# Border between a batch's two cores moved from token 1280 to 1312, keys and values of the first core up to 1344, eight weight slots on the first core

**Profiler page.** One profiled execution on the slowest core, in us unless ns is written; L12 is line 12 of the kernel. 1 busy time (PEld: TensorE's weight loads), 2 busy tenths in 40 slices (PEclk: granted clock), 3 DMA queues, 4 the chain that ended last, 5 costly groups with the idle time before them and its releaser, 6 DMA issues.

```text
span 3446.6 us, 51293 instructions; the slowest of 8 cores (3272.5 to 3446.6 us)
## 1 busy us (share of the span) xinstructions
PE 3312.8 (96%) x19909; PEld 1772.5 (51%) x19909; DVE 1086.3 (32%) x1946; ACT 561.2 (16%) x1034; POOL 273.6 (8%) x521
## 2 busy tenths in 40 slices
PE   4999999999987999999999999999999999999997
PEld 1444444444445544444444436777755566666654
DVE  3412121212254322121202063345654222122175
ACT  3000000000122100000000032346642000000032
POOL 0000000000000000000000000000001101101110
PEclk9999999999998999999999999999999999999998
DMA  6544444444365444444544434444446665566674
GB/s 157 86 74 75 79 80 74 74 80 79 62 136 134 87 73 81 79 74 74 80 78 75 74 65 87 74 82 89 89 80 132 108 101 103 99 102 103 99 141 122
DMA packets 109683, 313.66 MB, mean 91 GB/s; under 512 B 18240, under 2 KB 31488, under 8 KB 109312
## 3 DMA queue, kind: packets, MB, share of 16 engines
q0 software_dynamic: 74560, 270.70, 46.8%
q1 hardware_dynamic: 34880, 39.60, 3.9%
HBM read 569.36 MB, written 11.57 MB: 169 GB/s over the span
## 4 chain that ended last, share of the span: by engine, by line
PE 91%; DVE 4%; DMA 2%; issue 1%; SPq 1%; ACT 1%; DVEq 0%; POOL 0%; ACTq 0%; POOLq 0%
PE bank L427 49%; PE bank L448 23%; PE bank L538 6%; PE bank L530 4%; PE bank L653 2%; PE bank L678 2%; PE bank L579 1%; PE bank L488 1%; PE bank L555 1%; DVE t1acc_l L921 1%; SPq L1280 1%; DVE X_l L933 1%; PE bank L478 1%; DMA W_l<-wg 1%; DVE H_l L979 1%
## 5 line engine op out<-in xcount | busy, mean ns | idle before, releaser
L448 PE MATMUL bank<-A_l,W_l 128*128 128x512 bf16 (+1 forms) x4224 | 844.1, 361 | 6.7 <-DVE H_l L979 6.2
L448 PEld LDWEIGHTS bank<-A_l,W_l 128*128 128x128 bf16 x4224 | 411.3, 98 | 437.0 <-issue 19.7
L427 PE MATMUL bank<-X_l,W_l 128*128 128x512 bf16 x2816 | 623.6, 383 | 8.6 <-DVE X_l L933 6.3
L427 PE MATMUL bank<-SX_l,W_l 128*128 128x512 bf16 x2816 | 608.8, 379 | 0.0
L979 DVE SCALAR_TENSOR_TENSOR H_l<-bank,H_l 128x512 f32<-128x512 f32 (+1 forms) x576 | 371.9, 646 | 408.1 <-PE bank L448 405.2
L959 DVE TENSOR_TENSOR A_l<-bank,t1silu_l 128x512 bf16<-128x512 f32 x176 | 121.7, 691 | 1079.2 <-PE bank L427 1079.2
L427 PEld LDWEIGHTS bank<-X_l,W_l 128*128 128x128 bf16 x2816 | 276.5, 98 | 356.4 <-issue 30.3
L427 PE MATMUL bank<-Y_l,W_l 128*128 128x384 bf16 x2816 | 459.1, 326 | 0.4 <-DVE Y_l L933 0.4
L427 PEld LDWEIGHTS bank<-SX_l,W_l 128*128 128x128 bf16 x2816 | 275.5, 98 | 332.0
L427 PEld LDWEIGHTS bank<-Y_l,W_l 128*128 128x128 bf16 x2816 | 275.4, 98 | 183.2 <-issue 1.5
L755 ACT ACTIVATE t1silu_l<-bank 128x512 f32<-128x512 f32 x176 | 105.1, 597 | 1576.6 <-PE bank L427 1576.5
(11 more groups left out here) (104 smaller groups left out, 1609.4 us busy)
## 6 DMA issues: line engine op xcount, KB each, us to landing
W_l<-gu POOLq DMA_DIRECT2D x264, 512.0 KB, 5.6
W_l<-dn POOLq DMA_DIRECT2D x132, 512.0 KB, 5.7
W_l<-wi POOLq DMA_DIRECT2D x62, 512.0 KB, 5.9
H_l<-xT SPq DMA_DIRECT2D x16, 1024.0 KB, 18.0
W_l<-wg POOLq DMA_DIRECT2D x26, 576.0 KB, 6.5
W_l<-wo POOLq DMA_DIRECT2D x26, 512.0 KB, 7.0
out<-H_l SPq DMA_DIRECT2D x8, 768.0 KB, 3.7
B_l<-s_fr SPq DMA_DIRECT2D x8, 384.0 KB, 8.5
```

The source lines that it names most:

```text
L427: ins = nc.tensor.matmul(bank[b0 + half][:, 0:w], lhsT=wt[:, c * 128:(c + 1) * 128], rhs=XN[ph][:, c, a:a + w], start=c == 0, stop=c == 15)
L448: ins = nc.tensor.matmul(bk[:, 0:w], lhsT=wt[:, col:col + 128], rhs=f["a"][:, jl, a:a + w], start=jl == 0, stop=jl == nj - 1)
```

**Old kernel.**

| | before |
|---|---|
| time, median of 3 runs | 3442.46 us (lowest 3440.87) |
| the profiled execution: its time, and its span | 3447.64 us, 3446.6 us (core 5) |
| TensorE busy on core 5 | 3312.8 us (96%) |
| spans of the first cores (0, 2, 4, 6) | 3272.5 to 3276.4 us |
| spans of the second cores (1, 3, 5, 7) | 3436.4 to 3446.6 us |
| granted TensorE clock, all cores | 0.985 to 0.987 of 2.4 GHz |
| weight loads of the gate on core 5 | 26 of 576 KB, 6.5 us from issue to landing |

**Task.**

```python
h = h + 0.5 * swiglu(rms_norm(h, g_ffn1), w_ffn1_gu, w_ffn1_down)     # D 2048, FF 5632
z = rms_norm(h, g_mix) @ w_in                                         # q, k, v of 16 heads of 128, and 8 forget logits
o_a = chunked_relpos_attention(qa, ka, va, rel_bias)                  # heads 0-7: 64-token chunks, own chunk + 8 before
o_b = forgetting_attention(qb, kb, vb, fl + b_forget)                 # heads 8-15: causal, all earlier tokens
h = h + concat(o_a, o_b) @ w_out
h = h + 0.5 * swiglu(rms_norm(h, g_ffn2), w_ffn2_gu, w_ffn2_down)
h = h + sigmoid(rms_norm(h, g_ple) @ w_gate) * (p @ w_ple_proj)
out = rms_norm(h, g_final)
```

**Modification.** The border `SPLIT` goes to 1312. `FIRST` = 1344 is how far the first core does the first FFN, keys and values; it then has an eleventh key block of 64 keys. The first core's ring shrinks from nine to eight slots. Groups of tokens are cut anew on both cores, the fourth group of query blocks of the first core holds blocks 9 and 10 (block 10 has 32 queries), the second core's first block has 96 queries, and its first group behind the attention 352 tokens. The forget sums' tile is zeroed first, and rows of sums are loaded in two pieces where the border cuts a block.

```diff
--- before.py
+++ after.py
@@ -15,8 +15,8 @@
 EPS = 1e-6
 NEG = -1e30
 SCALE = 128 ** -0.5
-SPLIT = 1280
-SLOTS = 9
+SPLIT = 1312
+FIRST = 1344
 ITEM = 2304
 CHUNKS = [(0, 4)] + [(4 + 8 * i, 8) for i in range(5)]
 LAST = len(CHUNKS) - 1
@@ -59,7 +59,7 @@
             self.handle.wait_ge(self.sems[sem], value)
 
 
-SEMS = ([f"d_w{i}" for i in range(SLOTS)] + [f"d_x{g}{q}" for g in range(3) for q in range(4)]
+SEMS = ([f"d_w{i}" for i in range(9)] + [f"d_x{g}{q}" for g in range(3) for q in range(4)]
         + [f"d_sp{g}" for g in range(3)] + [f"d_rl{g}" for g in range(3)] + [f"d_p{g}" for g in range(3)]
         + [f"d_{n}{i}" for n in ("ks", "vs", "kl", "vl", "bt") for i in range(2)]
         + ["d_c", "d_cb", "d_fr", "d_xa", "d_xl", "d_out", "const",
@@ -74,7 +74,7 @@
     hi = SPLIT if early else SEQ
     blocks = [(qb, max(lo, qb * 128), min(hi, qb * 128 + 128)) for qb in range(lo // 128, (hi + 127) // 128)]
     groups, i = [], 0
-    for size in ((3, 3, 2, 2) if early else (3, 3)):
+    for size in ((3, 3, 3, 2) if early else (3, 3)):
         groups.append(blocks[i:i + size])
         i += size
     units = []
@@ -98,7 +98,7 @@
                 first, last = i == 0, i == len(kbs) - 1
                 width = lambda j: grp[j][2] - grp[j][1]
                 run = sorted(cov, key=lambda j: -width(j)) if first else sorted(cov, key=width)
-                units.append(dict(h=h, kb=kb, kw=min(128, hi - kb * 128), q0=grp[cov[0]][1] - lo, q1=grp[cov[-1]][2] - lo,
+                units.append(dict(h=h, kb=kb, kw=min(128, (FIRST if early else SEQ) - kb * 128), q0=grp[cov[0]][1] - lo, q1=grp[cov[-1]][2] - lo,
                                   a0=grp[cov[0]][1], blocks=[(j, grp[j][1] - lo, grp[j][2] - lo) for j in run],
                                   diag=[(grp[j][1], grp[j][2]) for j in cov if grp[j][0] == kb and h >= 8],
                                   first=first, last=last, g=h * len(groups) + gi,
@@ -117,13 +117,15 @@
     tag = "e" if early else "l"
 
 
-    NTOK = SPLIT if early else 1024
+    NTOK = FIRST if early else 1024
+    SLOTS = 8 if early else 9
     OWN = SPLIT if early else SEQ - SPLIT
     HOFF = 0 if early else 1024 - OWN
-    G1 = [(0, 256), (256, 512), (768, 512)] if early else [(0, 512), (512, 512)]
-    G2 = [(0, 512), (512, 512), (1024, 256)] if early else [(0, 384), (384, 384)]
+    G1 = [(0, 320), (320, 512), (832, 512)] if early else [(0, 512), (512, 512)]
+    G2 = [(0, 512), (512, 512), (1024, 288)] if early else [(0, 352), (352, 384)]
     TOK0 = 0 if early else 1024
-    KBS = SPLIT // 128 if early else 16
+    KTOK = FIRST if early else SEQ
+    KBS = (KTOK + 127) // 128
     NB = KBS if early else 8
 
 
@@ -166,7 +168,6 @@
         top[0] += (n + 31) // 32 * 32
         return t
 
-    KTOK = SPLIT if early else SEQ
     Qr = [att(f"Q{i}", [128, OWN], BF16) for i in range(2)]
     Kr = [att(f"K{i}", [128, KTOK], BF16) for i in range(2)]
     Vr = [att(f"V{i}", [128, KBS, 130], BF16) for i in range(2)]
@@ -177,12 +178,12 @@
     rden = [att(f"rden{i}", [128, 4], F32) for i in range(2)]
     if early:
         Q0 = put("Q0", [128, OWN], BF16, o_y + 4 * OWN * 2)
-        K0 = put("K0", [128, OWN], BF16, o_y + 5 * OWN * 2)
-        V0 = put("V0", [128, KBS, 130], BF16, o_y + 6 * OWN * 2)
-        B0 = put("B0", [128, 640], F32, o_y + 6 * OWN * 2 + 2624)
+        K0 = put("K0", [128, NTOK], BF16, o_y + 5 * OWN * 2)
+        V0 = put("V0", [128, KBS, 130], BF16, o_y + 6 * OWN * 2 + 64)
+        B0 = put("B0", [128, 640], F32, o_y + 6 * OWN * 2 + 64 + 2880)
         o_fl = o_ty + 2 * 2048
         pT = [put("pT0", [128, 2, 512], BF16, o_tx + temps), put("pT1", [128, 2, 512], BF16, o_x),
-              put("pT2", [128, 2, 256], BF16, o_x + 2048)]
+              put("pT2", [128, 2, 288], BF16, o_x + 2048)]
         XN = {"f1": X1, "mix": X1, "f2": Y, "gate": Y}
     else:
         SX = put("SX", [128, 16, 1024], BF16, o_s)
@@ -252,7 +253,8 @@
         per = 3 if h == 0 else 4
         if early:
             vs = [list(range(i, min(KBS, i + per))) for i in range(0, KBS, per)]
-            qs = ks = [dict(x=X1, c0=a, n=n, dst=a, g=g) for g, (a, n) in enumerate(G1)]
+            ks = [dict(x=X1, c0=a, n=n, dst=a, g=g) for g, (a, n) in enumerate(G1)]
+            qs = [dict(x=X1, c0=a, n=min(n, OWN - a), dst=a, g=g) for g, (a, n) in enumerate(G1)]
             seq = [("q", qs[0]), ("k", ks[0]), ("q", qs[1]), ("k", ks[1]), ("v", vs[0]), ("q", qs[2]), ("k", ks[2])]
             seq += [("v", v) for v in vs[1:]]
         else:
@@ -519,7 +521,7 @@
                 blk = pc["p"][m]
                 if not early and blk < 8:
                     PE.wait_ge("d_xl", at("d_xl", 0))
-                    lhs = XA[:, c, (blk - 6) * 128:(blk - 5) * 128]
+                    lhs, a, b = XA[:, c, (blk - 6) * 128:(blk - 5) * 128], 0, 128
                 else:
                     a = blk * 128 - TOK0
                     b = min(a + 128, NTOK)
@@ -527,7 +529,7 @@
                     if h == 0:
                         PE.wait_ge("xn", at("xn", ("mix", g, c)))
                     lhs = X1[:, c, a:b]
-                ins = nc.tensor.matmul(bk[:, m * wid:(m + 1) * wid], lhsT=lhs, rhs=wt[:, c * wid:(c + 1) * wid],
+                ins = nc.tensor.matmul(bk[0:b - a, m * wid:(m + 1) * wid], lhsT=lhs, rhs=wt[:, c * wid:(c + 1) * wid],
                                        start=c == 0, stop=c == 15)
             else:
                 p = pc["p"]
@@ -992,7 +994,8 @@
 
         def forget_input(fs, blk_row, psum):
 
-            nc.vector.tensor_tensor(out=fs["z"][:, blk_row, :], in0=psum, in1=bfg[:], op=ALU.add,
+            kw = psum.shape[0]
+            nc.vector.tensor_tensor(out=fs["z"][0:kw, blk_row, :], in0=psum, in1=bfg[0:kw, :], op=ALU.add,
                                     ).then_inc(S["fl"], tick("fl", (id_of(fs), blk_row)))
 
         def id_of(fs):
@@ -1077,8 +1080,13 @@
             if h == 0:
                 for m, blk in enumerate(blocks):
                     if blk >= fl_block0:
-                        forget_input(FB, blk - fl_block0, src[:, m, 128:136])
-            nc.vector.tensor_copy(out=v_of(h)[:, blocks[0]:blocks[-1] + 1, 0:128], in_=src[:, :, 0:128],
+                        kw = min(128, KTOK - blk * 128)
+                        forget_input(FB, blk - fl_block0, src[0:kw, m, 128:136])
+            whole = [b for b in blocks if b * 128 + 128 <= KTOK]
+            if whole != blocks:
+                kw = KTOK % 128
+                nc.vector.tensor_copy(out=v_of(h)[0:kw, blocks[-1], 0:128], in_=src[0:kw, len(whole), 0:128])
+            nc.vector.tensor_copy(out=v_of(h)[:, whole[0]:whole[-1] + 1, 0:128], in_=src[:, 0:len(whole), 0:128],
                                   ).then_inc(S["vc"], tick("vc", n))
 
         def score_terms(u):
@@ -1119,6 +1127,8 @@
             ins.then_inc(S["o"], tick("o", g))
 
         def attention():
+            nc.vector.memset(FB["z"][:], 0.0).then_inc(S["fl"], tick("fl", ("b", "zero")))
+            DVE.wait_ge("fl", at("fl", ("b", "zero")))
             nc.vector.memset(v_of(0)[:, :, 128:129], 1.0).then_inc(S["ones0"], tick("ones0", 0))
             for d in range(16):
                 normalise("mix", len(G1) - 1, d)
@@ -1290,9 +1300,20 @@
                 nc.sync.dma_start(out=b_of(h)[:, 0:640], in_=dram["bt"][h]).then_inc(S[sem], tick(sem, h, 16))
                 return
             fr = dram["s_fr"].rearrange("(b h) p -> h b p", h=8)[h - 8]
-            b0 = 0 if early else SPLIT // 128 - 8
-            nc.sync.dma_start(out=b_of(h)[:, 0:OWN].rearrange("q (b p) -> q b p", p=128),
-                              in_=fr[b0:b0 + OWN // 128].partition_broadcast(128)).then_inc(S[sem], tick(sem, h, 16))
+            r0 = 0 if early else 8
+            t, n = (0 if early else SPLIT), 0
+            while t < (SPLIT if early else SEQ):
+                blk, o = divmod(t, 128)
+                whole = ((SPLIT if early else SEQ) - t) // 128 if o == 0 else 0
+                if whole:
+                    nc.sync.dma_start(out=b_of(h)[:, n:n + whole * 128].rearrange("q (b p) -> q b p", p=128),
+                                      in_=fr[blk - r0:blk - r0 + whole].partition_broadcast(128)).then_inc(S[sem], tick(sem, h, 16))
+                    t, n = t + whole * 128, n + whole * 128
+                else:
+                    w = min(128 - o, (SPLIT if early else SEQ) - t)
+                    nc.sync.dma_start(out=b_of(h)[:, n:n + w], in_=fr[blk - r0, o:o + w].partition_broadcast(128),
+                                      ).then_inc(S[sem], tick(sem, h, 16))
+                    t, n = t + w, n + w
 
         def kv():
             SP.wait_ge("xn", at("xn", ("mixa", 1, 15)))
@@ -1396,9 +1417,9 @@
                 wg=din("wg", [16, 128, 2304]), gains=din("gains", [128, 80]), bfg=din("bfg", [128, 8]),
                 bt=din("bt", [8, 128, 640]), ones=din("ones", [128, 128]), tri=din("tri", [128, 128]),
```

(4 more changed lines are left out.)

**Predicted.** The slowest core sets the time, priced by the columns TensorE streams: second core 3446.6 - 41 = 3405 us, first core 3276.4 + 144 = 3420 us. It took 3417 us, 0.7% less, range 3400 to 3437 us.

**After the run.** Run time stayed within half a per cent, down by 0.22%.

The change took the kernel to 3437.0 to 3438.9 us, against 3440.9 to 3450.3 us before: ratio 0.9978, 95% interval 0.9969 to 0.9987. That is 0.22% faster. (These are nine of 20 runs of either kernel; in the others the cores of one die or of both ran at a lower clock, and the plain medians, 3577.75 us after and 3588.66 us before, hold such runs and are not compared.) The first cores now end the kernel.

What follows compares the result with a forecast made beforehand.

Steps and rivals of the forecast that it cites:

- 128 more value products: First core's attention: 128 more products of probabilities and values, with 24 more score units, would cost about 15 us.
- the term of the first FFN: First core, first FFN: 64 more tokens, priced by streamed columns, would add 57 us.
- the rest of the attention: First core's projections and attention, 42 us in all: keys and queries 10, value blocks 17, products and score units 15.
- the forecast's own sum: First core's whole span: 144 us more on 3276.4 us, giving 3420 us.
- Second core: Second core, behind its first FFN: 32 fewer own tokens, 97,280 columns, save 41 us, to 3405 us.
- FFNs of the first core: First core: 64 more tokens in the first FFN, 57 us, and 32 more in the second, 29 us.
- Eight slots: First core's shorter ring: one more late load, about 4 us in the gate pass and as much in output, 8 us.
- The feared end: Gate pass: 24.9 us burst doubles, output pass gets one as long; first core 3470 us; slower by over 2%: chance 0.02.
- The slower core changes: Whole kernel: the first core becomes slower than the second by some 15 us and sets the time.

**Why the forecast had the direction and the ends right, and the size three times too large.**

The forecast was 3417 us, 0.7% faster; measured were about 3437.7 us and 0.22%. The step that failed is one term of the sum for the first core: "128 more value products at up to 107.5/760 us, with 24 more score units, are about 15 us". Measured, that term is some 41 us: the first core's stage of projections and attention rose by 68.7 us, from 547.6 to 616.3 us, of which the busy time of the key and query projections takes 10 us and that of the value projections 16 us, as forecast. Even at its own price the term was short, since 128 x 107.5/760 is 18 us for the products alone.

- **Main cause.** The new border leaves the first core a block of 32 queries. Its 128 value products (probabilities times values) load only 32 columns of weights, amid matmuls with 128-wide weights. Around each, TensorE changes the shape of its weights, and the load of weights in another shape is not hidden behind the matmul ahead of it: behind a matmul of 160 columns it starts 0.16 us after that matmul's start in place of together with it. Each costs some 0.2 us beyond its streaming, and as the first core sets the time now, it all shows. With the same products and units but weights widened to 128 columns, the first core's attention took 596.2 us in place of 616.3 us and the kernel 3416.7 to 3418.8 us in place of 3437.0 to 3438.9 us. That it lands on the forecast 3417 us is partly luck, as the term of the first FFN was too high by 7 us, the rest of the attention too low by 6 us, and 3417 us was taken where the forecast's own sum gave 3420 us. With the weights widened to 64 columns only, nothing was gained (3438.3 us in one run). With 112 of the products left out the stage took 591.4 us, so the wide products themselves cost only 4.8 us. The forecast priced a narrow product by the mean of wide ones, 107.5 us for 760. The 96-wide block of the second core does cost no more than a wide one.
- **Rest of the attention.** The stage rose by 68.7 us where 42 us were forecast in all; the widening explains 20 us of the 26 us that the forecast lacked. Sixteen products with 64 keys and 32 queries kept their gaps when widened, about 0.2 us each or 3 us by the timeline; the remaining 3 us were not isolated. The score matmuls and the projections of values with 64-wide weights, of the last 64 tokens, are candidates.
- **Second core.** Forecast 41 us less, to 3405 us; its span fell from 3446.6 to 3407.5 us. Pricing by columns held.
- **FFNs of the first core.** Forecast 57 us for the first, from 64 more tokens; it rose by 50.1 us, or by 54.4 us against the kernel before with eight slots on the first core, where this stage is 4.3 us shorter for a reason that was not isolated. The second: 29 us forecast, 27.3 us measured.
- **Eight slots.** Forecast 8 us in the two passes, output and gate. With the first core's ring alone cut from nine slots to eight in the kernel before, the first cores' mean span rose by 5.9 us: 6 to 11 us in the passes, less 4.3 us in the first FFN, which the forecast did not have.
- **The feared end.** The forecast read a 24.9 us row of the chain as a wait of the gate pass, and feared that it would double once both partners reach that pass together. The row is the time of one weight load from issue to landing; TensorE waited 10.0 us for the gate's weights in the whole pass before and 9.8 us after, the longest time 2.7 and 1.7 us. The partners' passes now start 46 us apart (3238.6 and 3284.5 us), and the load took 25.7 us. With wide weights, or with 112 of the products left out, the pass took 5 us more, with 12.5 and 14.0 us of such waits.
- **The slower core changes.** Forecast with a 15 us lead of the first core over the second; it is 28 us (3435.8 and 3408.0 us). This move cost the first core 158 us and spared the second 39 us, so of the 170 us between them the kernel got back only 8 us (0.22%).

**What to carry to other kernels.**

Price a border or tile size by the shapes it leaves behind, not by columns alone: look for matmuls with 32 or 64 weight columns (or 64 contraction rows) strewn among full-width ones, and count the switches. Where the further columns may be filled with anything, widen the weights to the full 128: here one line, 20 us on the core that sets the time. When work moves between cores that don't share all of it, forecast both cores and check which one ends the kernel afterwards.

**What the runs showed of the hardware that was not expected.**

A matmul with 32- or 64-column weights among 128-column ones started 0.10 us late, and the next one of full width came another 0.1 us late; by the whole stage it was 0.18 us for each product of 129 streamed columns, whose own streaming was 0.04 us. The same was read of products with 64 contraction rows and 128 weight columns (0.25 us behind a score matmul of 384 columns in place of 0.16 us). Weights of 96 columns showed no gap, and neither did a 64-wide product behind a 64-wide matmul (0.05 us).

The delay lies in the load of weights: in one shape with the matmul ahead, a load started together with that matmul; in another shape it started 0.16 us later, behind a matmul of 160 streamed columns. TensorE's rows of idle time don't show this cost, as a matmul is counted busy for its latency. It is seen in the starts in the timeline, in busy time split by form, and in the idle time of the weight loads (PEld), which was 19.9 us ahead of 112 loads of 32 columns (0.18 us each) and 44.5 us ahead of 760 loads of 128 columns (0.06 us each). The mode rule of the Trainium skill, page TensorEngine Tiling (Array Packing), section Key Properties, fits each of these readings, if a matmul with 64 or 32 weight columns, or 64 contraction rows, runs in the mode of that size.

The mean granted clock was between 0.983 and 0.989 on every core of these profiles. In the first core's attention it was 0.99 after the change and 0.98 with wide weights, so it can't have given the 20 us. Differences of a few microseconds between whole spans are not safe from it: 0.002 of the clock is, as an estimate, some 7 us of a span of 3435.8 us.
